# Layer one's opening of a hybrid decoder trunk: x's first tile after the spread coefficients, modulation ahead of the statistics, table widening first, squarings on GpSimd

## The chip, the cores and the metric

One Trainium2 chip, the program on 8 of its cores. Each core takes one prompt of the batch (2048 positions) and 16 of the 128 samples, with all weights; no core waits for another. The time is device microseconds of the slowest core.

## What is computed

Two layers. The opening of a layer is what the change touches:

```python
mod = (silu(c) @ w_ada + b_ada)                  # sh1, sc1, gt1, sh2, sc2, gt2
h = rmsnorm(x, g_norm1) * (1.0 + sc1) + sh1
proj = h @ w_in                                  # 5*D columns: u, v, S5 input, gate A, gate B
...
dt = exp(log_dt); a_bar = exp(lam * dt)          # S5: a diagonal complex state
b_bar = ((a_bar - 1.0) / lam) * b_mat            # per channel group of 16
bu = einsum(xs, b_bar); hs = associative_scan(a_bar, bu)
y = Re(einsum(hs, c_mat)) + d_skip * xs
```

The rest (chunked spatial gating, GLU, output projection, squared-ReLU MLP of 4*D, final norm) stays as it is.

## The kernel before

x lies transposed (features on partitions, 8 blocks of 128) in five tiles of columns: four of 416 and one of 400, whose last 16 columns are the samples. Weights pass through three slots of `wts` (8 blocks of 128 by 512, bf16) in a fixed order: modulation blocks 0 to 3, S halves 0 and 1, V half 0, modulation block 4, and so on. GpSimd issues them, each as two casting loads, after the slot's last user is done. It issues S half 1 only after x's tile 1 has landed, and V half 0 after tile 3.

Every engine's program is written out by hand, with semaphores between them; an engine works strictly in that order.

The opening of layer one, until about 160 us:
- SyncE issues c, x's tile 0, four small constants, the spread loads (eight loads that broadcast the coefficients in `acoef` over partitions, into `arena`), then x's tiles 1, 2, 3, each behind a landing.
- ScalarE issues the loads of lambda, B and C, computes exponentials and a sine for the coefficients, stores them to DRAM (`acoef`, four stores), and then squares x's tiles (`norm_squares`), takes the root of the statistics (`norm_root`), applies scale and shift (`norm_b`), and in between widens tables (`expand`: it writes a 128x512 table four times under masks).
- VectorE computes the coefficients (`coefficients`), squares them eight times (`square`, three times for the 8th power, five more for the 256th), makes the state tables (`("s", 1)`: the product with B, then one complex product per step `tau`) and the feature tables (`("c", 1)`, tables 0 to 7, in `GW`; table n+2 writes where table n lay, so it waits until ScalarE has widened that), adds the modulation bias (`modulation`), multiplies x's tiles by the root (`norm`), and copies S out of PSUM (`s_evac`).
- TensorE computes tile 0's statistics (`stat`), modulation blocks (`ada`), then S for each tile in 8 units, with the next tile's statistics after the fourth unit (the second, from tile 2 on). Modulation's four blocks follow tile 0's statistics.

A generator on each engine (`for_states`, `for_features`) makes the tables; `advance(g, n)` takes n steps of one. This interleaves them with x's work.

After that come the state sums (`states`), V, U, gates and so on, where TensorE is the busy engine; VectorE's `scan` uses the powers of the coefficients (`A8R`, `A8I`, `ABR`, `ABI` in `s5c`).

## Time and profile before

| | before |
|---|---|
| median of 3 runs | 2055.17 us (2052.17 to 2178.89) |
| profiled execution | 2054.78 us |
| its span, slowest core (2) | 2053.2 us |
| spans of the 8 cores | 2039.0 to 2053.2 us |
| TensorE busy | 1926.4 us, 94% |
| VectorE, ScalarE, GpSimd busy | 1233.3, 922.7, 156.0 us |
| TensorE busy from 0 to 58 us | 7.4 us |

The profile page gives busy time, the chain that ended last and the costliest groups; its trace gives each instruction with its start, its duration and what ended the idle time ahead of it. All rows below are of core 2. Spans on GpSimd are rough.

### The profile page before, as it was taken

Reading aid. Unit: us, or ns where it says so; the run is one execution under the profiler, and the core shown is the slowest. Engines: PE = TensorE matmul, PEld = TensorE weight load, DVE = VectorE, ACT = ScalarE, POOL = GpSimd, SP = SyncE. Lnnn points to the kernel's source line nnn. Section 1 sums busy time; section 2 is a strip of 40 time slices with the busy share of each in tenths; the row PEclk is TensorE's granted clock in tenths of the full one; section 3 lists DMA queues with packets and bytes.
Section 4 is the critical chain, followed back from the end, with each engine's and each line's share of the span. In section 5 each row is a group of like instructions: output and inputs, shape, how many; then the busy total and the mean of one; then the engine's idle time right before and its main releaser. Section 6 shows DMA issues by size and latency. Waiting matters only on the chain.

```text
span 2053.2 us, 38289 instructions; the slowest of 8 cores (2039.0 to 2053.2 us)
## 1 busy us (share of the span) xinstructions
PE 1926.4 (94%) x13577; PEld 1063.7 (52%) x13608; DVE 1233.3 (60%) x2671; ACT 922.7 (45%) x1871; POOL 156.0 (8%) x203
## 2 busy tenths in 40 slices
PE   1687999999999999999999899998999999999997
PEld 0244445554555555555555544554555555555554
DVE  6877888962664475576462588885366324343457
ACT  3865743454466334334066584445437530302113
POOL 1001101001000111011000100100000000000000
PEclk9889999999999999999999999999999999999998
DMA  9734544317541566776446321201753142222114
GB/s 182 165 102 95 66 60 57 63 56 145 91 112 27 84 107 120 124 134 112 74 144 163 55 43 22 42 26 59 153 123 82 21 63 42 42 41 37 27 21 166
DMA packets 156459, 171.87 MB, mean 84 GB/s; under 512 B 7728, under 2 KB 151216, under 8 KB 156144
## 3 DMA queue, kind: packets, MB, share of 16 engines
q0 software_dynamic: 91728, 99.40, 31.9%
q1 hardware_dynamic: 33184, 51.76, 7.9%
q10 hardware_dynamic: 31360, 18.26, 3.4%
q8 instruction: 113, 1.85, 0.4%
q14 instruction: 74, 0.61, 0.1%
HBM read 225.32 MB, written 32.96 MB: 126 GB/s over the span
## 4 chain that ended last, share of the span: by engine, by line
PE 75%; DVE 13%; issue 6%; ACT 3%; DMA 3%; DVEq 0%; POOL 0%; ACTq 0%; POOLq 0%; SPq 0%
PE ps L346 55%; PE ps L347 8%; DVE sb_arena L1267 8%; PE ps L494 3%; PE ps L565 3%; PE ps L587 2%; PE ps L474 2%; DVE sb_bB L1267 1%; DMA sb_wts<-w_ada 1%; PE ps L368 1%; DMA sb_wts<-w_in 1%; PE ps L357 1%; ACT sb_hb L1004 1%; DVE sb_bB L1502 1%; ACT sb_arena L669 0%
## 5 line engine op out<-in xcount | busy, mean ns | idle before, releaser
L346 PE MATMUL ps<-sb_hb,sb_wts 128*128 128x416 bf16 (+2 forms) x4461 | 902.0, 342 | 30.2 <-DVE sb_bA L1360 13.8
L346 PEld LDWEIGHTS ps<-sb_hb,sb_wts 128*128 128x128 bf16 x4480 | 432.2, 99 | 382.0 <-issue 50.3
L1334 DVE SCALAR_TENSOR_TENSOR sb_x<-ps,sb_mod,sb_x 128x416 f32<-128x416 f32 (+1 forms) x400 | 248.2, 642 | 161.4 <-PE ps L347 160.6
L346 PE MATMUL ps<-sb_bA,sb_wts 128*128 128x416 bf16 (+1 forms) x1680 | 332.3, 338 | 1.3 <-ACT sb_bA L1155 1.3
L346 PE MATMUL ps<-sb_bB,sb_wts 128*128 128x416 bf16 (+1 forms) x1680 | 332.3, 338 | 0.9 <-DVE sb_x L1334 0.9
L1039 ACT ACTIVATE sb_tb<-ps 128x416 bf16<-128x416 f32 (+1 forms) x320 | 157.1, 514 | 340.4 <-PE ps L347 320.7
L346 PEld LDWEIGHTS ps<-sb_bB,sb_wts 128*128 128x128 bf16 x1680 | 164.2, 98 | 129.6 <-issue 1.2
L346 PEld LDWEIGHTS ps<-sb_bA,sb_wts 128*128 128x128 bf16 x1680 | 163.8, 98 | 129.1 <-issue 1.5
L347 PE MATMUL ps<-sb_hb,sb_wts 128*128 128x416 bf16 (+3 forms) x640 | 218.1, 341 | 0.1
L1004 ACT ACTIVATE sb_hb<-sb_x 128x416 bf16<-128x416 f32 (+1 forms) x200 | 95.5, 535 | 173.4 <-DVE sb_x L1334 153.1
L1267 DVE TENSOR_TENSOR sb_arena<-sb_arena,sb_s5c 128x1024 f32<-128x1024 f32 (+2 forms) x152 | 150.3, 997 | 14.7 <-DVE sb_arena L1267 0.5
L1267 DVE TENSOR_TENSOR sb_bB<-sb_tb 128x416 bf16<-128x416 bf16 (+1 forms) x160 | 58.6, 373 | 139.2 <-ACT sb_tb L1039 138.9
L1267 DVE TENSOR_TENSOR sb_bA<-sb_tb 128x416 bf16<-128x416 bf16 (+1 forms) x160 | 59.0, 373 | 129.8 <-ACT sb_tb L1039 128.9
L1267 DVE TENSOR_TENSOR sb_aux<-sb_x,sb_aux 128x416 f32<-128x416 f32 (+1 forms) x160 | 89.4, 587 | 60.8 <-ACT sb_hb L1026 34.5
L494 PE MATMUL ps<-sb_wts,sb_hb 128*128 128x512 bf16 x500 | 113.4, 387 | 1.7 <-ACT sb_x L1053 0.6
L669 ACT ACTIVATE sb_aux<-sb_arena,sb_msk 128x256 bf16<-128x256 f32 x144 | 61.4, 496 | 100.3 <-DVE sb_arena L820 84.2
L1026 ACT ACTIVATE sb_hb<-sb_aux,sb_mod 128x416 bf16<-128x416 f32 (+1 forms) x160 | 101.3, 714 | 10.9 <-DVE sb_aux L1267 10.3
L1267 DVE TENSOR_TENSOR sb_arena<-sb_arena 128x448 f32<-128x448 f32 (+3 forms) x160 | 89.1, 563 | 16.2 <-DVE sb_arena L1267 0.9
L1267 DVE TENSOR_TENSOR sb_arena<-sb_x,sb_arena 128x512 f32<-128x512 bf16 x124 | 85.8, 692 | 12.9
L347 PEld LDWEIGHTS ps<-sb_hb,sb_wts 128*128 128x128 bf16 x640 | 63.1, 99 | 51.9 <-issue 2.3
L1267 DVE TENSOR_TENSOR sb_bB<-sb_bB,sb_tb 128x416 bf16<-128x416 bf16 (+2 forms) x240 | 87.7, 366 | 1.1 <-ACT sb_tb L1112 1.0
L1118 ACT ACTIVATE sb_x<-sb_arena 128x512 bf16<-128x512 f32 x64 | 42.5, 664 | 101.2 <-DVE sb_arena L1267 100.9
(158 smaller groups left out, 1740.8 us busy)
## 6 DMA issues: line engine op xcount, KB each, us to landing
sb_wts<-w_ff POOLq DMA_DIRECT2D x64, 512.0 KB, 8.5
sb_wts<-w_ada POOLq DMA_DIRECT2D x48, 512.0 KB, 10.2
sb_wts<-w_in POOLq DMA_DIRECT2D x40, 512.0 KB, 10.1
sb_x<-xT SPq DMA_DIRECT2D x8, 1664.0 KB, 18.8
sb_wts<-tctab POOLq DMA_DIRECT2D x16, 640.0 KB, 4.2
xs<-sb_x SPq DMA_DIRECT2D x4, 1664.0 KB, 6.2
sb_x<-xs SPq DMA_DIRECT2D x4, 1664.0 KB, 18.9
yT<-sb_x SPq DMA_DIRECT2D x4, 1664.0 KB, 6.2
```

The lines of the kernel that those rows point to most:

```text
L346: h.matmul(bank[:, 0:tn], lhsT=wts[:, s, k, 128 * mm:128 * mm + 128], rhs=bufk(src, k, t0, tn), start=(k == 0), stop=False)
L347: h.matmul(bank[:, 0:tn], lhsT=wts[:, s, 7, 128 * mm:128 * mm + 128], rhs=bufk(src, 7, t0, tn), start=False, stop=True).then_inc(mm_done.s ...
L474: ins = h.matmul(bq[q][:, 256 * ri:256 * ri + 256].rearrange("p (b c) -> p b c", b=16), lhsT=GW[p, k, 7 - j, ri, :], rhs=place(k, j, 1)[p, ...
L494: ins = h.matmul(bank[:], lhsT=hb[:, k * NT + i * 128:k * NT + i * 128 + 128], rhs=wts[:, s, k, :], start=(k == 0), stop=(k == 7))
L565: h.matmul(bank[:, 256 * (lo - 2 * b):512].rearrange("p (i b c) -> p i b c", i=n, b=16), lhsT=KTx[:, k % 4, tau, :], rhs=place(k, lo - tau ...
L669: return h.activation(out=out, in_=in_, func=AF.Identity, scale=msk[:, col:col + 1])
L1004: done(h.activation(out=bufk(hb, k, t0, tn), in_=xt(ti)[:, k, :], func=AF.Square), ("sq", N, ti, k))
L1026: done(h.activation(out=bufk(hb, k, t0, hc), in_=tmp[(8 * j + k) % 3][:, 0:hc], func=AF.Identity, scale=mod[:, sc + k, 0:1], bias=mod[:, s ...
L1039: done(h.activation(out=slot[:, 0:tn], in_=pst_of[name, l, m, ti][:, 0:tn], func=AF.Relu), (name, l, m, ti))
L1118: done(h.activation(out=Hst[:, :, :, :, i, :].rearrange("p g r a w -> p (g r a) w"), in_=now.rearrange("p (n w) -> p n w", w=2), func=AF.C ...
L1267: done(h.tensor_tensor(out=out, in0=in0, in1=in1, op=op), key)
L1334: done(h.scalar_tensor_tensor(out=x[:, m, 0:hc], in0=p[:, 0:hc], scalar=mod[:, gate + m, 0:1], in1=x[:, m, 0:hc], op0=ALU.mult, op1=ALU.ad ...
```

## The change

- `first_norm_and_s`: modulation blocks 0 to 2 stand ahead of tile 0's statistics on TensorE, block 3 behind.
- `coefficients` ends with the copies of the coefficients. The eight squarings become `powers()`, which VectorE calls for layer two alone; for layer one `first_powers()` does them on GpSimd, right after the issue of S half 0, with `bias_b` as scratch.
- Who needed the powers waits for GpSimd now (`scan`, `mixing_bias`); the spread loads and `advanced_samples` wait for the copies alone.
- SyncE: tile 0 of x is issued behind the spread loads and the landing of modulation block 0; `ident` and `gfin` behind tile 2, with a semaphore of their own, for which `v_finish` waits.
- ScalarE: the first widenings stand ahead of tile 0's squarings, and one widening between squarings and root, one between root and application.
- VectorE: four feature tables instead of two ahead of the modulation; one instead of two at two later places.

```diff
--- before.py
+++ after.py
@@ -403,9 +404,10 @@
 
         def first_norm_and_s():
             N = ("n1", 0)
+            for b in range(3):
+                ada(0, b)
             stat(N, 0)
-            for b in range(4):
-                ada(0, b)
+            ada(0, 3)
             slots = [weights(("S", 0, 0))]
             for ti in UP:
 
@@ -898,21 +901,25 @@
                 h.tensor_copy(out=s5c[:, i, :], in_=sml(12 + i)[:, 0:32]).then_inc(dve_done.sem, dve_done.one())
             h.tensor_copy(out=A8R, in_=a_r[:, 0:32]).then_inc(dve_done.sem, dve_done.one())
             h.tensor_copy(out=A8I, in_=a_i[:, 0:32]).then_inc(dve_done.sem, dve_done.one())
-            for _ in range(3):
-                square(A8R, A8I)
-            yield
-            last()
-            h.tensor_copy(out=ABR, in_=A8R).then_inc(dve_done.sem, dve_done.one())
-            h.tensor_copy(out=ABI, in_=A8I).then_inc(dve_done.sem, dve_done.one())
-            for i in range(5):
-                square(ABR, ABI)
-                if i == 1:
+            dve_done.now["copied", l] = dve_done.n
+
+        def powers():
+
+            for i in range(8):
+                if i == 3:
+                    last()
+                    h.tensor_copy(out=ABR, in_=A8R).then_inc(dve_done.sem, dve_done.one())
+                    h.tensor_copy(out=ABI, in_=A8I).then_inc(dve_done.sem, dve_done.one())
+                square(*((A8R, A8I) if i < 3 else (ABR, ABI)))
+                if i in (2, 4):
                     yield
             dve_done.now["powers", l] = dve_done.n
 
         for part, hf in parts:
             if part == "a":
                 yield from coefficients()
+                if l:
+                    yield from powers()
                 yield
             elif part == "s":
                 if l and hf:
@@ -933,7 +940,8 @@
                 yield
                 for tau in range(1, 9):
                     (sr, si), (o_r, o_i) = ((v[2], v[3]), (v[0], v[1])) if tau % 2 else ((v[0], v[1]), (v[2], v[3]))
-                    e.wait_ge(act_done, act_done.at(("wc", l, hf, tau - 2)))
+                    if tau > 1:
+                        e.wait_ge(act_done, act_done.at(("wc", l, hf, tau - 2)))
                     last()
                     cmul(o_r, o_i, sr, si, f[0], f[1], v[4], v[7], ("wc", l, hf, tau))
                     yield
@@ -1186,18 +1194,21 @@
         done(h.activation(out=cs_bf[:], in_=c_sb, func=AF.Silu), "cs")
         advance(coef_act(e, h, 0), 20)
         N = ("n1", 0)
-        norm_a(N, UP, 0)
         e.wait_ge(const_ld, const_ld.at("all"))
         for_states, for_features = first_act_s(e, h), first_act_c(e, h)
         advance(for_states, 2)
         advance(for_features, 1)
+        norm_squares(N, UP, 0)
+        advance(for_features, 1)
+        norm_root(N, UP, 0)
+        advance(for_features, 1)
         norm_b(N, UP, 0)
-        advance(for_features, 2)
+        advance(for_features, 1)
         norm_squares(N, UP, 1)
         advance(for_features, 1)
         norm_root(N, UP, 1)
         norm_b(N, UP, 1)
-        advance(for_features, 2)
+        advance(for_features, 1)
         norm_squares(N, UP, 2)
         advance(for_features, 1)
         norm_root(N, UP, 2)
@@ -1401,6 +1412,8 @@
                 e.wait_ge(tab_st[i], tab_st[i].at(("tc", l)))
             if l:
                 e.wait_ge(sp_st, sp_st.at(l - 1))
+            else:
+                e.wait_ge(pool_done, pool_done.at(("powers", 0)))
             last()
             done(h.tensor_copy(out=imag, in_=A8I))
             for ri in range(2):
@@ -1478,6 +1491,7 @@
             tt(wsm[:], wsm[:], tmask[:].unsqueeze(1).to_broadcast([128, 4, 128]), ALU.mult, ("wsm", l))
 
         def v_finish(l):
+            e.wait_ge(late_const, late_const.at("all"))
             e.wait_ge(act_done, act_done.at(("vq", l, 1, 16)))
             tt(vrs[:], vss[:, 0, :], vss[:, 1, :], ALU.add)
             last()
@@ -1606,18 +1620,18 @@
         advance(gen_dve(e, h, 0, [("a", 0)]), 20)
         for_states, for_features = gen_dve(e, h, 0, [("s", 1)]), gen_dve(e, h, 0, [("c", 1)])
         advance(for_states, 4)
-        advance(for_features, 2)
+        advance(for_features, 4)
         e.wait_ge(const_ld, const_ld.at("all"))
         for b in range(4):
             modulation(0, b)
         norm(N, UP, 0)
-        advance(for_features, 2)
+        advance(for_features, 1)
         s_evac(0, 0, 4)
         advance(for_features, 1)
         norm(N, UP, 1)
         advance(for_features, 1)
         s_evac(0, 4, 8)
-        advance(for_features, 2)
+        advance(for_features, 1)
         norm(N, UP, 2)
         s_evac(1)
         advance(for_states, 2)
@@ -1715,6 +1729,8 @@
         def mixing_bias(l):
             if l:
                 e.wait_ge(dve_done, dve_done.at(("mix", l - 1, 7, 4)))
+            else:
+                e.wait_ge(pool_done, pool_done.at(("powers", 0)))
             h.dma_start(out=bias_b[:].rearrange("p h t -> p (h t)"), in_=bsp[l].to_broadcast([128, 512])).then_inc(
                 cast_ld.sem, cast_ld.dma(("bias", l)))
 
@@ -1723,7 +1739,7 @@
             v = lambda t: t.rearrange("p (g r t) -> p g r t", g=32, r=2)
             bc = lambda f: f.unsqueeze(2).unsqueeze(3).to_broadcast([128, 32, 2, 16])
             e.wait_ge(h0_ld, h0_ld.at(l))
-            e.wait_ge(dve_done, dve_done.at(("powers", l)))
+            e.wait_ge(dve_done, dve_done.at(("copied", l)))
 
             e.wait_ge(mm_done, mm_done.at(("Q", l, 0, 0)))
             tt(v(hT13), v(h0f), bc(AR), ALU.mult)
@@ -1731,8 +1747,23 @@
             tt(v(h0f)[:, :, 0, :], v(hT13)[:, :, 0, :], v(hT24)[:, :, 1, :], ALU.subtract)
             tt(v(h0f)[:, :, 1, :], v(hT13)[:, :, 1, :], v(hT24)[:, :, 0, :], ALU.add, ("hT", l))
 
+        def first_powers():
+
+            t = [bias_b[:].rearrange("p h t -> p (h t)").bitcast(F32)[:, 32 * i:32 * i + 32] for i in range(3)]
+            e.wait_ge(dve_done, dve_done.at(("copied", 0)))
+            for i in range(8):
+                rr, ii = (A8R, A8I) if i < 4 else (ABR, ABI)
+                o_r, o_i = (A8R, A8I) if i < 3 else (ABR, ABI)
+                tt(t[0], rr, rr, ALU.mult)
+                tt(t[1], ii, ii, ALU.mult)
+                tt(t[2], rr, ii, ALU.mult)
+                tt(o_r, t[0], t[1], ALU.subtract)
+                tt(o_i, t[2], t[2], ALU.add, ("powers", 0))
+
         def after_issue(key):
             name, l, b = key
+            if key == ("S", 0, 0):
+                first_powers()
             if key == ("V", l, 0):
                 mixing_bias(l)
                 advanced_samples(l)
@@ -1761,19 +1792,22 @@
             return t3[:, :, t0:t0 + tn]
 
         h.dma_start(out=c_sb, in_=cT.rearrange("(k p) n -> p k n", p=128)).then_inc(cs_ld.sem, cs_ld.dma("cs"))
-        h.dma_start(out=xt(0), in_=cols(xT3, 0)).then_inc(x_ld[0].sem, x_ld[0].dma("first"))
-        for o, i in ((vec_sb[:], vecs.rearrange("l p n -> p l n")), (msk[:], msk_d), (ident[:], ident_d), (gfin_sb[:], gfin)):
+        for o, i in ((vec_sb[:], vecs.rearrange("l p n -> p l n")), (msk[:], msk_d)):
             h.dma_start(out=o, in_=i).then_inc(const_ld.sem, const_ld.dma("all"))
         e.wait_ge(ac_st, ac_st.at(0))
-        e.wait_ge(dve_done, dve_done.at(("powers", 0)))
+        e.wait_ge(dve_done, dve_done.at(("copied", 0)))
         for g in range(8):
             src = ac_d[0:1, 8 * g:8 * g + 8, :, :].rearrange("o k i n -> o (k i n)")
             h.dma_start(out=arena[16 * g:16 * g + 16, :], in_=src.to_broadcast([16, 2048])).then_inc(car_ld.sem, car_ld.dma(0))
+        e.wait_ge(w_ld[0], w_ld[0].at(("ada", 0, 0)))
+        h.dma_start(out=xt(0), in_=cols(xT3, 0)).then_inc(x_ld[0].sem, x_ld[0].dma("first"))
 
         e.wait_ge(w_ld[1], w_ld[1].at(("S", 0, 0)))
         h.dma_start(out=xt(1), in_=cols(xT3, 1)).then_inc(x_ld[1].sem, x_ld[1].dma("first"))
         e.wait_ge(w_ld[2], w_ld[2].at(("S", 0, 1)))
         h.dma_start(out=xt(2), in_=cols(xT3, 2)).then_inc(x_ld[2].sem, x_ld[2].dma("first"))
+        for o, i in ((ident[:], ident_d), (gfin_sb[:], gfin)):
+            h.dma_start(out=o, in_=i).then_inc(late_const.sem, late_const.dma("all"))
         e.wait_ge(x_ld[2], x_ld[2].at("first"))
         h.dma_start(out=xt(3), in_=cols(xT3, 3)).then_inc(x_ld[3].sem, x_ld[3].dma("first"))
 
```

The order in which SyncE issues its first loads, before the change. `sb_x<-xT` is a tile of x, `sb_arena<-acoef` the spread loads:

```order
L1763 DMA sb_aux<-cT 128x8x17
L1764 DMA sb_x<-xT 128x8x416
L1766 DMA sb_vec_sb<-vecs 128x2x96
L1766 DMA sb_msk<-msk 128x6
L1766 DMA sb_ident<-ident 128x128
L1766 DMA sb_gfin_sb<-gfin 128x8
L1771 DMA sb_arena<-acoef 16x2048 [waits ac_st,dve_done]
L1771 DMA sb_arena<-acoef 16x2048 x7
L1774 DMA sb_x<-xT 128x8x416 [waits w_ld1]
```

And of the change:

```order
L1794 DMA sb_aux<-cT 128x8x17
L1796 DMA sb_vec_sb<-vecs 128x2x96
L1796 DMA sb_msk<-msk 128x6
L1801 DMA sb_arena<-acoef 16x2048 [waits ac_st,dve_done]
L1801 DMA sb_arena<-acoef 16x2048 x7
L1803 DMA sb_x<-xT 128x8x416 [waits w_ld0]
L1806 DMA sb_x<-xT 128x8x416 [waits w_ld1]
```

Tile 0 of x moved from second place to the place behind the eight spread loads.

ScalarE, from the stores of the coefficients to the application of tile 0, before. `sb_hb<-sb_x` is a squaring of x, `expand` writes `sb_x` or `sb_bB` from a table, `sb_aux<-ps` and `sb_aux<-sb_aux` are the root, `sb_hb<-sb_aux,sb_mod` the application:

```order
L1004 ACTIVATE sb_hb<-sb_x 128x416 [waits x_ld0]
L1004 ACTIVATE sb_hb<-sb_x 128x416 x7
L1015 ACTIVATE sb_aux<-ps,sb_epsb 128x416 [waits mm_done]
L1017 ACTIVATE sb_aux<-sb_aux 128x416 [waits act_done]
L669 ACTIVATE sb_x<-sb_bA,sb_msk 128x32x16 [waits const_ld,sin_ld,dve_done]
L669 ACTIVATE sb_x<-sb_bA,sb_msk 128x32x16 x3
L669 ACTIVATE sb_x<-sb_tb,sb_msk 128x32x16 x4
L669 ACTIVATE sb_bB<-sb_hb,sb_msk 128x8x64 [waits dve_done]
L669 ACTIVATE sb_bB<-sb_hb,sb_msk 128x8x64 x3
L1026 ACTIVATE sb_hb<-sb_aux,sb_mod 128x416 [waits dve_done] x8
```

And of the change, from the first widening of a feature table on:

```order
L671 ACTIVATE sb_bB<-sb_hb,sb_msk 128x8x64 [waits dve_done]
L671 ACTIVATE sb_bB<-sb_hb,sb_msk 128x8x64 x3
L1012 ACTIVATE sb_hb<-sb_x 128x416 [waits x_ld0]
L1012 ACTIVATE sb_hb<-sb_x 128x416 x7
L671 ACTIVATE sb_bB<-sb_arena,sb_msk 128x8x64 [waits dve_done]
L671 ACTIVATE sb_bB<-sb_arena,sb_msk 128x8x64 x3
L1023 ACTIVATE sb_aux<-ps,sb_epsb 128x416 [waits mm_done]
L1025 ACTIVATE sb_aux<-sb_aux 128x416 [waits act_done]
L671 ACTIVATE sb_bB<-sb_hb,sb_msk 128x8x64 [waits dve_done]
L671 ACTIVATE sb_bB<-sb_hb,sb_msk 128x8x64 x3
L1034 ACTIVATE sb_hb<-sb_aux,sb_mod 128x416 [waits dve_done] x8
```

The squarings of tile 0 moved behind three widenings (two state tables, one feature table), and two more widenings stand between them and the application.

## Rows read from the trace of the kernel before

**Rows 1.** The page: span, and the chain that ended last, shares by engine.
```profile
span 2053.2 us, 38289 instructions; the slowest of 8 cores (2039.0 to 2053.2 us)
...
PE 75%; DVE 13%; issue 6%; ACT 3%; DMA 3%; DVEq 0%; POOL 0%; ACTq 0%; POOLq 0%; SPq 0%
```

**Rows 2.** TensorE's waits, 0 to 170 us: total us, times, longest.
```profile
PE ps L368 <- DVE sb_s5c L906: 23.6, 1, 23.6
PE ps L357 <- DMA sb_wts<-w_ada: 20.8, 3, 10.0
PE ps L346 <- DVE sb_bA L1360: 13.8, 3, 4.7
PE ps L346 <- DVE sb_aux L1267: 7.2, 1, 7.2
```

**Rows 3.** In order of time: start, duration, engine, line, operation, count [idle before <-releaser].
```profile
19.40 2.65 ACTq L689 DMA_DIRECT2D acoef<-sb_arena  x4
...
20.56 0.40 DVE L820 TENSOR_TENSOR sb_arena<-sb_s5c 128x32 f32<-128x32 f32 x3 [0.53 <-DVE sb_s5c L900]
...
28.04 1.90 DVE L820 TENSOR_TENSOR sb_bA<-sb_x,sb_s5c 128x512 f32<-128x512 f32 x3
...
29.05 4.62 SPq L1771 DMA_DIRECT2D sb_arena<-acoef  x8
...
47.16 2.56 ACT L669 ACTIVATE sb_bB<-sb_hb,sb_msk 128x512 bf16<-128x512 f32 x4 [10.12 <-DVE sb_hb L820]
47.18 1.29 DVE L820 TENSOR_TENSOR sb_arena<-sb_hb,sb_arena 128x512 f32<-128x512 f32 x2
...
50.99 0.49 DVE L1267 TENSOR_TENSOR sb_mod<-ps,sb_vec_sb 128x68 f32<-128x68 f32 x3
...
53.12 5.13 ACT L1026 ACTIVATE sb_hb<-sb_aux,sb_mod 128x416 bf16<-128x416 f32 x8 [3.39 <-DVE sb_aux L1267]
...
65.80 0.34 PE L347 MATMUL ps<-sb_hb,sb_wts 128*128 128x416 bf16 x1
...
67.43 1.49 POOL L1713 DMA_DIRECT2D sb_wts<-w_in  x2 [30.93 <-DMA sb_x<-xT]
...
78.29 0.40 SPq L1776 DMA_DIRECT2D sb_x<-xT  x1
78.46 2.59 PE L346 MATMUL ps<-sb_hb,sb_wts 128*128 128x416 bf16 x7 [7.20 <-DVE sb_aux L1267]
...
86.39 3.63 ACT L1004 ACTIVATE sb_hb<-sb_x 128x416 bf16<-128x416 f32 x8 [0.83 <-DMA sb_x<-xT]
...
97.67 5.09 ACT L1026 ACTIVATE sb_hb<-sb_aux,sb_mod 128x416 bf16<-128x416 f32 x8
```

**Rows 4.** The chain that ended last: start, duration, what (loads after 35 us).
```profile
35.74 21.25 DMA sb_wts<-w_in
57.06 9.84 DMA sb_x<-xT
```

**Rows 5.** Loads issued by 30 us: count, KB each, median us from issue to landing.
```profile
sb_x<-xT SPq DMA_DIRECT2D x1, 1664.0 KB, 21.3
...
acoef<-sb_arena ACTq DMA_DIRECT2D x4, 16.0 KB, 6.9
```

**Rows 6.** The last two spread loads: issue ns, first and last start, landing.
```profile
L1771 SPq DMA_DIRECT2D sb_arena<-acoef x2: 420/460/499, 32.7 to 33.2; - x2
DMA to landing us min/median/max: 8.8/9.1/9.4
```

**Rows 7.** Stretches: busy us by engine, TensorE's clock, DMA share, GB/s.
```profile
0.00:27.00 27.00, 3.37 (x8) 0.94 (x9) 12.13 (x72) 8.72 (x15) 5.33 (x11) 1.00 0.94 190
27.00:58.00 31.00, 4.08 (x129) 3.76 (x127) 25.93 (x52) 14.89 (x23) 2.98 (x4) 1.00 1.09 160
```

**Rows 8.** GpSimd's products, by form: count, busy us, mean ns.
```profile
L1693 POOL TENSOR_TENSOR sb_x<-sb_x,sb_s5c 128x1024 f32<-128x1024 f32 x4 | 7.6, 1910 | 125.4 <-DVE sb_x L1369 67.0 <-PE ps L474 58.1
...
L1693 POOL TENSOR_TENSOR sb_x<-sb_x 128x512 f32<-128x512 f32 x4 | 5.1, 1279 | 0.6
```

12 lines of the change are left out of this document (7 added, 5 removed).

## The prediction, made before the changed kernel ran

> **What bounds the kernel now.** I read the page first, then TensorE's waits up to 170 us, then the opening in order of time, then the landing times of its loads. The page shows a program bound by TensorE: it is 75% of the chain that ended last, in a span of 2053.2 us [rows 1]. So an edit of the opening can move the end only by moving the moment from which TensorE runs without gaps, near 160 us. The waits up to 170 us say what holds it back until then: 23.6 us ahead of the first statistics, 20.8 us for the modulation weights, 7.2 us ahead of the second half of S (the row names VectorE, but what comes in just then is the weights that GpSimd issued at 67.43, and SyncE issues the tile that waits for them at 78.29), and 13.8 us in three waits for VectorE's copies of S out of PSUM [rows 2, 3].
>
> Ordered by time [rows 3], two chains run side by side. The first is the loads: all that is issued early keeps the DMA engines busy until the first S weights land at 57.0 (35.74 + 21.25); their landing releases x's tile 1, whose landing 9.8 us later, at 66.9, lets GpSimd issue the second S weights (67.43), which land at 78.3, and TensorE resumes at 78.46 [rows 4]. The second is compute: x's tile 0, issued at the start, landed 21.3 us later [rows 5], its squarings follow, VectorE's tables run from 28.04, modulation follows the fourth modulation block at 50.99, and tile 0 is ready at 58.3 (53.12 + 5.13). From then to 66.1 TensorE has four S units and then waits for loads, so up to 78 us compute has slack behind the load chain. After 78 us the order is fixed by ScalarE and VectorE: tile 2 is normalised until 102.8, and three later tiles each end in a wait of about 4.6 us for VectorE's copies [rows 2].
>
> **The change, part by part.** *Squarings of the coefficients leave VectorE.* 40 small operations and two copies, from 20.56 to 28.04: 7.5 us of VectorE [rows 3]. The B and C state tables, 11.8 us of three products with ScalarE's widening between them, then run from about 20.5 to 33.5. But the feature tables after them wait for the coefficients spread over partitions (eight loads into `arena`). These were issued at 29.05, because the four stores they read back were issued from 19.40 to 22.0 and took 6.9 us each, and landed at 42.6 (33.2 + 9.4) [rows 3, 5, 6]; the old feature tables could start only after 42.7, when the state tables were through (28.04, three products of 3.9, one widening between). SyncE's wait on the powers was therefore not the last one. Both chains were level, and VectorE's 7.5 us turns into a wait for the spread loads. Price: nothing gained, or some 3 us if the stores, with two fewer queues beside them, land in about half their 6.9 us (an estimate; it can't exceed the 9.1 us between 33.5 and 42.6). I take nothing, since the weights still fill the engines.
>
> *x's tile 0 moves behind the spread loads.* The bytes ahead of the first S weights are the same (x's 1664 KB, five weight blocks, tables, spread loads), less 68 KB of `ident` and `gfin`. The DMA share was at or above 0.94 from the start to 58 us [rows 7], so these weights still land near 57, and tile 1, the second S weights (78.3) and tile 2 (86.4) with them. But tile 0 is now issued at about 33.7 and its bytes lie in SyncE's queue behind loads that land at 42.6. Lower end: 42.6 plus 8.1 us, the quicker of the two tiles that had little beside them (9.8, and 8.1 from 78.3 to 86.4), less a latency that may overlap, so about 50. Upper end: 57, when everything is in. A weight block is 1024 rows of 2 KB and tile 0 is 1024 rows of 1664 bytes; if both queues take turns by row they end together. I take 53. The Trainium skill (DMA: Bandwidth & Descriptors, section on queues, rings and completion order) says that each engine takes turns between the queues it has work for, a packet at a time; by that tile 0 would end with the first S block, nearer 55 than 50. In this trace the rows bear it out: tile 0, issued at the start, took 21.3 us beside two other queues, more than twice tile 1's 9.8.
>
> *What tile 0's landing holds.* ScalarE's new order is: widen feature table 0, square tile 0, widen 1, statistics' root, widen 2, apply tile 0. VectorE makes feature tables 0 to 3 ahead of the modulation, and table 3 reuses buffers that widening 1 reads. Let A be the end of the squarings: landing plus 3.6. Durations [rows 3]: a table 3.9, a widening 2.6, four modulations 1.5, a normalisation's application 5.1 and its first product 0.7, root 1.3. Then: widening 1 ends A+2.6, table 3 A+6.5, modulation A+8.0, applying tile 0 runs A+8.7 to A+13.8 (before: until 58.3). The root of tile 0 and the widening behind it are done by A+7.7 and fit inside. TensorE's four units take 7.8 us: A+21.6, and statistics 1.6: A+23.2. ScalarE meanwhile: widening 3, squarings of tile 1 (A+20.0), widening 4 (A+22.6), root A+24.5. VectorE: table 4, four copies behind TensorE (A+22.3), table 5 (A+26.2), applying tile 1 A+26.9 to A+32.0. ScalarE: widening 5, squarings of tile 2 (A+38.2), widening 6 (A+40.8), root 2 (A+42.1), widening 7 (A+44.7), applying tile 2 to A+49.8. Before, that ended at 102.8. With A = 53 + 3.6 = 56.6 it ends at 106.4: 3.6 us later, and below a landing of 49.4 nothing is lost, because the second S weights at 78.3 and TensorE's order then hold as before (tile 2's application started at 97.67). From tile 2 on both kernels issue the same work, so the 3.6 us stay.
>
> *Modulation ahead of the statistics on TensorE.* Three blocks of 1.0 us move ahead, and their weights come freed sooner: the fourth block is issued near 21 us in place of 28.6 and the first S block near 27 in place of 35.0. They only queue, since the engines are full. Worth nothing: cover is the full DMA share.
>
> *Squarings on GpSimd.* 40 operations after the first S issue (about 28 us), each waiting for the last; behind them stands the issue of the second S half, which waits for tile 1 at 66.9 anyway. The nearest rows: GpSimd's product of 128x512 takes 1.28 us, of 128x1024 1.91 us [rows 8]. The two products give 0.65 us as fixed part and 0.69 us at 32 columns; with 0.1 us for the wait, 32 us, ending at 60. From below, VectorE's own pace for them, 7.5 us. Both end before 66.9; it costs nothing up to 0.96 us each. I take the upper one. [...]
>
> `ident` and `gfin` move behind tile 2, needed only after 200 us: nothing. Layer two's squarings keep their order. Sum against the profiled execution: 2054.8 (its span 2053.2 plus 1.6) + 3.6 = 2058.4; that execution lies 0.4 us under the median of 2055.2, so 2058.5.
>
> **Rivals.** *Nothing moves:* the stores land 3 us sooner and tile 0 by 49.4; then 2055. For it: two fewer transfers share the engines at 20 us. Against: the spread loads took 6.9 to 9.4 us with only weights beside them. *Faster:* the first S block lands at 53 because the weights are queued 8 us sooner and tile 0 is held back by SyncE's queue; tile 1 and the second S half move by 4, but the end only if tile 0 is also in by 46. Price 4 us: 2051. Against: a DMA share that had no hole to fill. *Slower, by GpSimd:* the squarings on GpSimd wait for VectorE's operations, each 0.69 us: 1.4 us each while VectorE works, 0.8 while it waits. Some 15 fall into its waits and 25 do not: 12 + 35 = 47 us, from 28 to 75, and the second S weights land 8 us late, at 86. TensorE's four upper units then end near 94, where my forecast has it start tile 1 at A+32.1 = 88.7: 5 us, so 2064. It decides from 1.0 us per operation. The Trainium skill (GPSIMD Engine Reference, specifications) says that GpSimd shares its SBUF interface with VectorE and contends with operations that read two SBUF inputs, as nearly all tables here do. No row of this trace has the two side by side at small sizes.
>
> **How the numbers follow.** Forecast (tile 0 between 50 and 57, 1 to 7 us lost): 0.58. Nothing moves: 0.22. Faster by some us: 0.10. GpSimd late: 0.10. A change of over 2% is 41 us, about what a measurement of this kernel can tell; TensorE's four largest waits ahead of 160 us sum to 65 us [rows 2], and most of it stays behind the loads, so faster by over 2% has 0.01, slower 0.02, within 0.97. The range takes in the forecast's 1 to 7 us, GpSimd's case (2064) and most of the faster one, with some us between executions: 2051 to 2065.
>
> **What would show it.** In the changed kernel: spread loads land near 42, with VectorE idle from about 33.5 until then (wrong if below 39); tile 0 lands at 50 to 57 and ScalarE's first squarings wait for it (wrong if they start at the end of the first widening); the first S weights at 57, the second at 78; GpSimd's last squaring before 66; tile 2 applied until 106. Wrong too if the wait ahead of TensorE's work for tile 1's upper half grows, or if a gap opens after 160 us.

## The result, and the profile after

The changed kernel takes 2069.06 us (median of 4), the kernel before 2054.84 beside it: a ratio of 1.0065 [1.0053, 1.0077], or 13 us slower. Forecast was 2058.5 us in a range of 2051 to 2065; the time is 10.6 us over the forecast and 4 over the range. That it is within 2% was given 0.97. Some executions run some per cent slower on one or both groups of four cores; every ratio here leaves these out, and the one profiled execution of `mod_first` below was such a one.

The profiled execution took 2070.36 us. The page of the changed kernel, against [rows 1]:

```profile
span 2068.8 us, 38344 instructions; the slowest of 8 cores (2049.7 to 2068.8 us)
...
PE 74%; DVE 13%; issue 5%; ACT 4%; DMA 3%; ACTq 1%; DVEq 0%; SPq 0%; POOL 0%; POOLq 0%
```

The span grew by 15.6 us and the shares of the chain hardly moved. All cores are later, not one: their mean span went from 2045.7 to 2057.5 us.

TensorE's waits of core 6, the slowest, from 0 to 180 us (total, times, longest), against [rows 2]:

```profile
PE ps L358 <- DMA sb_wts<-w_ada: 32.3, 3, 19.9
PE ps L369 <- ACT sb_hb L1012: 21.5, 1, 21.5
PE ps L347 <- DVE sb_bA L1371: 13.8, 3, 5.2
PE ps L347 <- ACT sb_hb L1034: 12.1, 1, 12.1
PE ps L347 <- DVE sb_hb L822: 3.6, 1, 3.6
```

The modulation waits first now, the first statistics (L369) wait last and for ScalarE's squarings (L1012), and the 7.2 us ahead of the second half of S are gone. The opening in order of time, same core, against [rows 3]:

```profile
29.61 4.49 SPq L1801 DMA_DIRECT2D sb_arena<-acoef  x8
34.20 0.41 SPq L1803 DMA_DIRECT2D sb_x<-xT  x1
...
44.56 1.35 DVE L822 TENSOR_TENSOR sb_hb<-sb_x,sb_arena 128x512 f32<-128x512 f32 x2 [10.75 <-DMA sb_arena<-acoef]
...
49.04 2.56 ACT L671 ACTIVATE sb_bB<-sb_hb,sb_msk 128x512 bf16<-128x512 f32 x4 [19.49 <-DVE sb_hb L822]
...
56.06 3.63 ACT L1012 ACTIVATE sb_hb<-sb_x 128x416 bf16<-128x416 f32 x8 [4.47 <-DMA sb_x<-xT]
...
58.92 0.39 SPq L1806 DMA_DIRECT2D sb_x<-xT  x1
...
66.96 1.56 POOL L1727 DMA_DIRECT2D sb_wts<-w_in  x2 [17.12 <-DMA sb_x<-xT]
68.03 5.11 ACT L1034 ACTIVATE sb_hb<-sb_aux,sb_mod 128x416 bf16<-128x416 f32 x8 [0.88 <-DVE sb_aux L1278]
73.28 2.59 PE L347 MATMUL ps<-sb_hb,sb_wts 128*128 128x416 bf16 x7 [12.10 <-ACT sb_hb L1034]
...
76.10 0.37 SPq L1808 DMA_DIRECT2D sb_x<-xT  x1
...
105.36 5.09 ACT L1034 ACTIVATE sb_hb<-sb_aux,sb_mod 128x416 bf16<-128x416 f32 x8
```

VectorE waits 10.75 us for the spread loads (44.56), as the prediction has it. x's tile 0, issued at 34.20, lands at 56.0 (over the eight cores 53.3 to 56.6, median 54.8). The first S weights are in at 58.9, tile 1 at 66.4 (GpSimd issues the next load at 66.96), the second S half at 76.1. Core 2 of the kernel before had 78.3 there, but the median over the cores is 76.1 in both kernels. Tile 2 is applied until 110.45, where it was 102.76 on core 2 before [rows 3]: 7.7 us, and 7.7 in the medians too (108.9 against 101.2).

GpSimd's squarings, by form, 28 to 60 us (count, busy, mean ns, idle before):

```profile
L1707 POOL TENSOR_TENSOR sb_bias_b<-sb_s5c 128x32 f32<-128x32 f32 x24 | 7.9, 330 | 3.3
L1707 POOL TENSOR_TENSOR sb_s5c<-sb_bias_b 128x32 f32<-128x32 f32 x16 | 5.8, 361 | 2.6 <-POOL sb_s5c L1707 0.5
```

They run from 30.21 to 49.8, 0.49 us each with the waits between them, and end 17.1 us ahead of GpSimd's next load.

Behind the opening, TensorE's waits of core 6 from 510 to 1130 us:

```profile
PE ps L347 <- DVE sb_x L1345: 4.4, 1, 4.4
PE ps L347 <- DMA sb_wts<-w_ff: 2.8, 1, 2.8
PE ps L347 <- ACT sb_tb L1047: 0.4, 1, 0.4
```

and of core 2, the slowest of the kernel before, in the same stretch:

```profile
PE ps L346 <- DVE sb_x L1334: 0.9, 1, 0.9
```

This splits the 15.6 us between the slowest cores. The first matmul of layer one's states comes at 167.6 us (before 159.9), of layer two's at 1152.6 (before 1135.4). So 7.7 us are lost in the opening, 9.5 between the two, and 1.6 won back behind. The 9.5 are those two waits and more, as TensorE's rows in order of time show (core 6, changed kernel):

```profile
626.52 0.34 PE L348 MATMUL ps<-sb_hb,sb_wts 128*128 128x416 bf16 x1
629.70 2.35 PE L347 MATMUL ps<-sb_hb,sb_wts 128*128 128x416 bf16 x7 [2.85 <-DMA sb_wts<-w_ff]
631.85 0.55 PE L348 MATMUL ps<-sb_hb,sb_wts 128*128 128x416 bf16 x1
632.20 1.98 PE L347 MATMUL ps<-sb_hb,sb_wts 128*128 128x416 bf16 x7
634.02 0.34 PE L348 MATMUL ps<-sb_hb,sb_wts 128*128 128x416 bf16 x1
634.19 1.39 PE L347 MATMUL ps<-sb_hb,sb_wts 128*128 128x416 bf16 x7
...
878.86 2.34 PE L347 MATMUL ps<-sb_bB,sb_wts 128*128 128x416 bf16 x7 [4.44 <-DVE sb_x L1345]
...
883.35 1.39 PE L347 MATMUL ps<-sb_bB,sb_wts 128*128 128x416 bf16 x7
```

and the stretches around the first (us, busy by engine, granted clock, DMA share, GB/s):

```profile
629.00:634.00 5.00, 4.30 (x15) 1.99 (x16) 2.76 (x7) 4.09 (x9) 0.00 (x0) 0.66 0.77 121
634.00:639.00 5.00, 5.00 (x31) 2.82 (x29) 1.13 (x3) 1.88 (x4) 0.00 (x0) 1.00 0.00 0
```

A unit is eight matmuls of 416 columns that sum into one block of output. Behind a wait of 2.85 us two units take 4.49 us (629.70 to 634.19) in place of 2.81 (two of 1.40, as from 634.19 on). The granted clock is 0.66 over that stretch, so part of it at the lower level, 1.2 GHz. Behind the 4.44 us wait it is again 4.49 us for two units, at 0.72 over the stretch from 878 to 884. Each of the two waits costs 1.7 us on top of itself: 2.85 + 4.44 + 2 x 1.68 = 10.6, less the 0.9 that was there before. In the second TensorE waits for VectorE to add the MLP's output to x, which frees a block of output. Ahead of that addition VectorE itself waited, for a load of layer two (`Bic`, an input of its feature tables):

```profile
875.46 2.69 DVE L822 TENSOR_TENSOR sb_arena<-sb_arena 128x256 f32<-128x256 f32 x6 [7.79 <-DMA sb_arena<-Bic]
```

### The profile page after: what moved, and what is told of

Same layout as the page of the kernel before. It is cut to its first block, busy times and chain, and to the rows that moved or that the text cites. A ratio compares the mean times of both kernels' runs of the same rounds, so it can differ in the third digit from the quotient of the medians.

```text
span 2068.8 us, 38344 instructions; the slowest of 8 cores (2049.7 to 2068.8 us)
## 1 busy us (share of the span) xinstructions
PE 1928.3 (93%) x13608; PEld 1063.3 (51%) x13608; DVE 1228.7 (59%) x2629; ACT 922.4 (45%) x1871; POOL 169.8 (8%) x243
## 4 chain that ended last, share of the span: by engine, by line
PE 74%; DVE 13%; issue 5%; ACT 4%; DMA 3%; ACTq 1%; DVEq 0%; SPq 0%; POOL 0%; POOLq 0%
PE ps L347 55%; PE ps L348 8%; DVE sb_arena L1278 7%; PE ps L496 3%; PE ps L567 3%; PE ps L589 2%; PE ps L476 1%; PE ps L369 1%; DVE sb_bB L1278 1%; DMA sb_x<-xT 1%; DVE sb_arena L822 1%; DMA sb_wts<-w_ff 1%; PE ps L358 1%; DMA sb_arena<-Bic 1%; ACT sb_hb L1012 1%
## 5 line engine op out<-in xcount | busy, mean ns | idle before, releaser
L347 PE MATMUL ps<-sb_hb,sb_wts 128*128 128x416 bf16 (+3 forms) x4480 | 905.5, 342 | 33.6 <-DVE sb_bA L1371 13.8
L348 PE MATMUL ps<-sb_hb,sb_wts 128*128 128x416 bf16 (+3 forms) x640 | 218.6, 342 | 0.0
L1012 ACT ACTIVATE sb_hb<-sb_x 128x416 bf16<-128x416 f32 (+1 forms) x200 | 95.5, 535 | 166.9 <-DVE sb_x L1345 153.7
```

The source lines that it names most:

```text
L347: h.matmul(bank[:, 0:tn], lhsT=wts[:, s, k, 128 * mm:128 * mm + 128], rhs=bufk(src, k, t0, tn), start=(k == 0), stop=False)
L348: h.matmul(bank[:, 0:tn], lhsT=wts[:, s, 7, 128 * mm:128 * mm + 128], rhs=bufk(src, 7, t0, tn), start=False, stop=True).then_inc(mm_done.s ...
L1012: done(h.activation(out=bufk(hb, k, t0, tn), in_=xt(ti)[:, k, :], func=AF.Square), ("sq", N, ti, k))
```

## The experiments

Theory after the result: (a) the 7.7 us of the opening are tile 0's landing, 56.0 in place of 53; (b) what comes behind is a surcharge: the load of an MLP weight block and VectorE's wait for the second group of layer two's loads for its feature tables (eight spread loads and two of B), late by chance of how the cores stand to one another. Rival to (a): GpSimd's squarings or the order of modulation and statistics. Rival to (b): the changed work itself. Ratios are to the kernel before, on the same chip. "States' start" is the first matmul of layer one's states, the median over the eight cores of the profiled execution: 158.3 before, 166.1 in the changed kernel (165.5 and 165.6 in two more executions of it).

### The opening

**x's tile 0 second on SyncE again**, the rest of the change kept.

```diff
         h.dma_start(out=c_sb, ...
+        h.dma_start(out=xt(0), in_=cols(xT3, 0))...
...
-        e.wait_ge(w_ld[0], w_ld[0].at(("ada", 0, 0)))
-        h.dma_start(out=xt(0), in_=cols(xT3, 0))...
```

> The changed kernel with one thing undone: x's tile 0 is issued in second place on SyncE again, as before; all else stays as changed. Theory (the late landing of tile 0 costs the time): tile 0 lands near 23 us, its squarings start when the first feature table is widened (about 50 to 52 us, in place of 56.1), they end at A = 54 to 56, tile 2 is applied until A + 49.8 = 104 to 106 us (before 102.8, changed 110.5), the states start at 160 to 163 us and the time is 2055 to 2060 us. Rival (the new order of tables on VectorE and ScalarE costs it, whenever tile 0 lands): tile 2 is applied until 109 us or later and the time stays at 2066 us or more.

1.0032 [1.0019, 1.0045], 2059.5 us; states' start 159.8. Half of the loss goes, and 6.3 of the opening's 7.8 us. So the landing is worth 6 to 7 us in both. But 6.6 us of the loss stay (3.9 to 9.2 by the interval), of which the states' start has 1.5. The first squarings now wait for the first widening, not for a load (core 2):

```profile
44.15 1.36 DVE L822 TENSOR_TENSOR sb_hb<-sb_x,sb_arena 128x512 f32<-128x512 f32 x2 [7.20 <-DMA sb_arena<-acoef]
...
48.63 2.56 ACT L671 ACTIVATE sb_bB<-sb_hb,sb_msk 128x512 bf16<-128x512 f32 x4 [15.80 <-DVE sb_hb L822]
51.10 3.61 ACT L1012 ACTIVATE sb_hb<-sb_x 128x416 bf16<-128x416 f32 x8
```

**Tile 0 between**: issued at 20.2 us, ahead of the spread loads.

> The changed kernel with SyncE's issue of tile 0 just ahead of the wait for the coefficient stores, so at about 20 us, behind modulation block 0 and in front of the spread loads. Theory: tile 0 lands at 35 to 42 us, ahead of the first widening, so its own landing costs nothing; but in SyncE's queue the spread loads lie behind it and land 0 to 5 us later (44 to 49), and the end of the squarings, A, is their landing plus 11: 55 to 60 us, tile 2 applied until 105 to 110, states start at 161 to 166 us: 2060 to 2067 us, between x_second and the change. Rival (the order of the two does not matter for the spread loads, each queue entry takes its turn): 2058 to 2060 us, like x_second.

1.0039 [1.0024, 1.0054], 2063.5 us; states' start 163.5. Tile 0 took 19.3 us to land on core 2, the squarings start at 52.70, and the first feature table starts 1 to 2 us later than in the changed kernel (45.75, median 45.6 against 43.9). Between the two, as expected.

**Squarings on GpSimd alone**, in the kernel before.

```diff
-            for _ in range(3):
-                square(A8R, A8I)
...
+            if key == ("S", 0, 0):
+                first_powers()
```

> The kernel before with one part of the change: layer one's squarings on GpSimd, the spread loads waiting for the copies alone. Theory: VectorE is through with the state tables at about 35 us and then waits for the spread loads, which land at 42 to 45 us as before; the rest keeps its times, GpSimd ends before tile 1 has landed: 2053 to 2057 us. Rival (GpSimd's operations and VectorE's slow one another, or the spread loads land earlier by what SyncE no longer waits): over 2060 us in the first case, under 2052 in the second.

1.0015 [1.0002, 1.0027], 2057.9 us; states' start 155.4. The opening gains 2.9 us and the time does not, it is 3 us longer: the slowest core of the profiled execution starts its states at 158.5 and ends at 2055.7. GpSimd costs the opening nothing, and the gain doesn't reach the slowest core; where the 3 us go was not found.

**Squarings back on VectorE**, with tile 0 second; the spread loads wait for them again.

```diff
-                if l:
-                    yield from powers()
+                yield from powers()
...
-            if key == ("S", 0, 0):
-                first_powers()
```

> The changed kernel with tile 0 of x in second place on SyncE (as in the run x_second, 2059.5 us), and in addition layer one's squarings back on VectorE, the spread loads waiting for them again. Theory (the spread loads' landing at 42 to 45 us, not VectorE, starts the feature tables): the state tables end at 42.7 us in place of 34, the feature tables start at 43 to 45 as in x_second, and neither the states' start (160 us) nor the time (2058 to 2061 us) moves. Rival (VectorE's 7.5 us count): the states start 3 to 8 us later, 2062 to 2067 us.

1.0032 [1.0009, 1.0054], 2059.3 us; states' start 160.0: the same as with GpSimd. The feature tables start after a wait for the spread loads either way (core 2):

```profile
43.21 1.29 DVE L822 TENSOR_TENSOR sb_hb<-sb_x,sb_arena 128x512 f32<-128x512 f32 x2 [1.80 <-DMA sb_arena<-acoef]
```

7.20 us of wait became 1.80, and the start moved by 0.9.

**Modulation ahead of the statistics, alone**, in the kernel before.

```diff
+            for b in range(3):
+                ada(0, b)
             stat(N, 0)
-            for b in range(4):
-                ada(0, b)
+            ada(0, 3)
```

> The kernel before with one part of the change: on TensorE the modulation blocks 0 to 2 stand ahead of tile 0's statistics. Theory: nothing, as the DMA engines are full and the weights only queue earlier; the statistics now wait for block 2 (44.4 us in place of 23.6), so the root of tile 0 on ScalarE, and with it all that stands behind it there (the widening of the state tables, which VectorE's next tables wait for), comes at 46 us in place of 28.6. By that ScalarE's order costs: first widening at 49 in place of 32, tile 2 applied until 110 to 118 us, 2064 to 2072 us. Rival (cover holds, as there is slack until 78 us): 2053 to 2057 us.

1.0089 [1.0064, 1.0113]: the largest loss of all. Of its trace I use only the opening. ScalarE waits 21.70 us for the statistics until 47.21, and widens the state tables, which stand behind the root in the order of before, only then (core 4):

```profile
47.21 1.28 ACT L1016 ACT_TABLE_LOAD   x1 [21.70 <-PE ps L368]
```

The states' start is 172.1.

**Statistics ahead of the modulation again**, with tile 0 second: the other half of that pair.

```diff
-            for b in range(3):
-                ada(0, b)
             stat(N, 0)
-            ada(0, 3)
+            for b in range(4):
+                ada(0, b)
```

> The changed kernel with two parts undone: x's first tile is again SyncE's second load, and TensorE does the tile's statistics ahead of the modulation blocks, as before. What is left of the change: squarings on GpSimd, feature tables widened ahead of the tile, small loads moved behind. With the first tile second but the modulation first the time was 2059.5 and 2059.3 us (with squarings on VectorE), 4 to 5 us above the kernel before. Theory A (these 4 us are the widening of feature tables ahead of the tile's squarings, which then wait until 49 to 52 us): the same 2058 to 2061. Theory B (they are the modulation ahead of the statistics): 2054 to 2056. By A the first statistics also still start after 47 us, since ScalarE's order decides.

1.0076 [1.0058, 1.0093], 2067.1 us; states' start 168.1. Both theories missed in the time: this edit costs 8.3 us of opening against `x_second`. TensorE's waits and GpSimd's loads (core 4):

```profile
PE ps L369 <- DVE sb_arena L821: 50.5, 1, 50.5
```

```profile
55.53 1.48 POOL L1726 DMA_DIRECT2D sb_wts<-w_ada  x2 [48.83 <-PE ps L358]
56.99 1.50 POOL L1726 DMA_DIRECT2D sb_wts<-w_in  x2
```

The squarings of tile 0 stand behind the first widening (49.87 here), so statistics ahead of the modulation hold all of TensorE until then, its weight buffers come free at 55 us, and the first S weights are issued at 57.0 in place of 34.4. So "modulation ahead of the statistics" harms with ScalarE's old order and is needed with its new one: the two edits belong together.

**The second S half without its wait for x's tile 1**, on the kernel with the squarings on GpSimd.

```diff
-            if key == ("S", 0, 1):
-                e.wait_ge(x_ld[1], x_ld[1].at("first"))
```

> pool_only (the kernel before with layer one's squarings on GpSimd) without GpSimd's wait for x's tile 1 ahead of the second half of the S weights: both are in flight from 57 us on. If the load chain (first S weights, tile 1, second S weights, each after the last) bounds the opening, the second half lands near 72 in place of 76 to 78, tile 1 later (72 in place of 66), tile 2 follows sooner, and the states start 1 to 4 us sooner than in pool_only (155): 2050 to 2056 us. If tile 1's later landing costs what the weights gain: same or up to 3 us later.

1.0018 [1.0007, 1.0029], 2060.7 us; states' start 159.6, 4.2 us later than with the wait. Tile 1 and the weights are then in flight together (10.9 and 11.6 us to landing on core 2). In the time nothing shows (1.0015 with the wait), but nothing is gained by leaving it out either.

### Behind the opening

**The changed kernel again**, twice. First:

> The changed kernel, profiled once more. Of its 14 us the opening explains 8 (the states start at 166 in place of 158 us, median of the cores). The rest came in the first profile from a weight load of layer one's MLP that landed 13.3 to 14.0 us after its issue near 615 us on five cores (5.7 to 9.5 before), and TensorE needs it after 11 to 12. Theory (two neighbouring cores, 0 and 1, 2 and 3 and so on, slow one another when they issue it within about 1 us): in this execution again the states start at 164 to 168 us, and late landings (13 us or more) are found in those pairs alone whose issues lie within 1.2 us. Rival (the change itself makes that load slow): 13 us or more on most cores whatever the distance within a pair. Time 2066 to 2070 us.

1.0068 [1.0043, 1.0093], 2068.3 us, states' start 165.5. Core 6 again ends last, with a wait of 4.8 us at 877 us:

```profile
876.58 2.58 PE L347 MATMUL ps<-sb_bB,sb_wts 128*128 128x416 bf16 x7 [4.82 <-DVE sb_x L1345]
```

No core waits over 1 us at 629 here: the pairs of cores issue that load 1.6 us or more apart, and it lands after 11.0 us at most. So whether it lands late in close pairs alone was not put to the test, but the loss is there without any late landing of it. Then, beside `after_hold` and `hold_light` below:

> The changed kernel unchanged, beside the two above on one chip: 2067 to 2070 us; single waits of 1 to 5 us near 629 or 870 us on some cores, not the same ones as before, since they follow the cores' distances.

1.0060 [1.0032, 1.0088]; the profiled execution took 2061.1 us, the others 2067.0 to 2072.8. Its slowest core has only one such wait (core 0, 510 to 1130 us):

```profile
PE ps L347 <- DMA sb_wts<-w_ff: 3.0, 1, 3.0
PE ps L347 <- DVE sb_x L1345: 0.2, 1, 0.2
```

The waits change core and kind from execution to execution, the loss stays.

**A delay of 8 us on VectorE** ahead of tile 2's normalisation, in the kernel before, and then **one of 13 us**.

```diff
         advance(for_features, 2)
+        done(h.memset(smp[:], 0.0))
+        for _ in range(20):
+            last()
+            tt(smp[:], smp[:], smp[:], ALU.add)
         norm(N, UP, 2)
```

> The kernel before with 21 small dependent operations on VectorE (on the samples' scratch tile, about 8 us) ahead of tile 2's normalisation, so that the opening ends some 8 us later by another cause than that of the change. It separates the two parts of the 14 us: if all that is lost comes from the opening, the time goes up by what the states start later, 6 to 9 us: 2061 to 2064 us. If a late opening costs more behind it (the cores come to the weight loads in step, and a load in the MLP of layer one comes late), it is 2066 us or more.

1.0030 [1.0017, 1.0044], 2060.4 us; states' start 161.5. Of 8 us put in, 3.2 reach the states. The time is 6.2 us longer (3.5 to 9.0 by the interval), so this doesn't tell whether a later opening costs more than itself; the slowest core of the profiled execution starts its states 4.4 us later than the slowest of before (164.3 against 159.9) and has no wait over 0.5 us between 510 and 1130 us.

> The kernel before with 35 small dependent operations of VectorE (0.38 us each, about 13 us) ahead of the normalisation of tile 2, nothing else. It is the earlier delay of 8 us made longer: that one moved the states' start by 3.2 us in the median core and the time by 5.5. Theory (the downstream surcharge comes from cores being put at other distances, by any delay of the opening): the states start 7 to 10 us later (165 to 168) and the time rises by 8 to 15 us, 2063 to 2070, with single waits of TensorE of 1 to 5 us near 629 or 870 us on some cores. Rival (the surcharge belongs to the change, not to a late opening): the time rises by just what the states' start does, within 1 us, and no such wait is found.

With 34 additions: 1.0061 [1.0041, 1.0080], 2065.3 us; states' start 169.5. The opening is 11.2 us later and the time 12.5 by the ratio, so the surcharge is about 1 us and inside the interval. The rival is nearer to this than the theory: a later opening alone doesn't bring 6 us. The single waits are there, but smaller (core 4, the slowest, 510 to 1130 us; the first at 874 us, the second at 629):

```profile
PE ps L346 <- DVE sb_x L1334: 2.5, 1, 2.5
PE ps L346 <- DMA sb_wts<-w_ff: 0.9, 1, 0.9
```

**VectorE's first product on layer two's spread coefficients held back by one step**, in the changed kernel.

```diff
                 if l:
                     yield
                     yield
+                    if hf == 0:
+                        yield
                 e.wait_ge(cin_ld, cin_ld.at((l, hf)))
```

(and the same third `yield` in ScalarE's part)

> The changed kernel with one difference: in layer one's MLP, VectorE's and ScalarE's steps that build layer two's first feature tables are each held back by one more step (four units, about 5.6 us), so that VectorE's first product on the freshly spread coefficients does not stand, still waiting for its loads, ahead of the residual additions that TensorE needs. In the changed kernel VectorE waited there 5.5 to 8.2 us and TensorE then up to 4.4 us near 879 us, on the slowest core. Theory (the slowest core's loss behind the opening is made of such waits, which long load times turn up): no wait of TensorE for the residual addition is over 0.6 us near 870 us on any core, and the slowest core ends 2 to 5 us earlier: 2064 to 2067 us against the changed kernel's 2069. Rival (the wait is made up for later, or the slowest core is bound by something after it): the same 2068 to 2070.

1.0074 [1.0040, 1.0107]. The hold was put at the wrong group: what waits near 870 us is the second (`hf` 1), and both its loads and its product moved by 5.7 us. VectorE waited up to 9.2 us there, TensorE 2.2 on core 0. This run says nothing on the question.

**The same, with half a weight block.**

```diff
+                kk = 2 if key == ("fu0", 0, 1) else 4
-                h.dma_start(out=wts[:, s, 4 * j:4 * j + 4, :], ...
+                h.dma_start(out=wts[:, s, 4 * j:4 * j + kk, :], ...
```

This leaves out half of the block's rows: TensorE multiplies by what the buffer held before, so the outputs are not the reference's, while its work stays the same.

> The same, and also the load of the MLP's second weight block of layer one brings only half of its rows (the other half of the buffer keeps old weights, so this block's products are not the reference's; TensorE does the same work on it). In the changed kernel this load landed 13.3 to 14.0 us after its issue on five cores, and TensorE waited 2.4 to 3.1 us at about 629 us; in the kernel before it landed in 7.1 to 9.5 us and no core waited. Theory (the opening's 8 us grow to 14 because these two waits are added on the slowest cores): no wait at 629 us and none at 870, start of layer two's states minus start of layer one's back to the before kernel's 973 to 976 us on every core, and the time at 2060 to 2063 us. Rival (other things make up the rest): 2066 or more.

1.0054 [1.0036, 1.0072], 2063.9 us. The wait at 629 us is gone on every core, those near 876 stay (3.3, 3.1, 2.2, 2.0 us), and so does nearly all of the loss: the rival.

**The hold at the right group** (`if hf:`).

> The changed kernel with VectorE's and ScalarE's steps of layer two's second group of feature tables held back by one more step (four units, 5.7 us) behind the issue of their loads; the earlier run held back the first group, so the second group's loads moved with its product. Theory (this wait is part of what is lost behind the opening): VectorE waits at most 3 us for the second group's loads near 870 us, TensorE's waits for the residual addition there are under 0.6 us on every core, and the time is 2 to 4 us under the changed kernel's of this call. Rival (it is made up for later): the same as the changed kernel's within 1 us.

1.0055 [1.0034, 1.0075], 2067.4 us, against 1.0060 for the changed kernel beside it. No wait near 870 us is left on any core, and the time is the same: the rival. The slowest core is the one whose weight load comes late (core 3):

```profile
PE ps L347 <- DMA sb_wts<-w_ff: 3.3, 1, 3.3
```

**Hold and lighter weight load.**

> The same hold, and the second weight block of layer one's MLP brings only half of its rows (its products are not the reference's; TensorE's work is the same), so that it lands in time. Theory (both waits together are what the changed kernel loses behind its opening, beyond the 8 us by which its states start later): no wait over 0.8 us between 510 and 1130 us on any core, the stretch from the start of layer one's states to that of layer two's 973 to 976 us on every core, and the time 4 to 6 us under the changed kernel's of this call. Rival: less than 2 us under it.

1.0030 [1.0018, 1.0042], 2062.6 us: 3 thousandths under the changed kernel, 5 to 6 us, as the theory had it. The interval overlaps with that of the changed kernel beside it ([1.0032, 1.0088]) by 1 thousandth, and not with its first ([1.0053, 1.0077]). Of the slowest core, 5, from 510 to 1130 us:

```profile
PE ps L347 <- ACT sb_tb L1051: 1.3, 2, 1.0
PE ps L347 <- DVE sb_x L1349: 0.4, 1, 0.4
```

One wait of 1.0 us is left where none over 0.8 was expected, and the stretch between the two layers' states is 975 to 979 us, not 973 to 976. What remains of the loss, 6 to 7 us, is the states' start (165.2, 6.9 us later than before). The hold alone gave 1.0055 and the lighter weight load with the other waits left in (`both_off`) 1.0054, so neither wait alone is what the changed kernel loses: taken away singly they leave some 4 us of loss behind the opening, taken away together about none. As the profiled execution of the changed kernel in this group took only 2061.1 us, this rests on the ratios, and on few executions.

**Can the opening's gain be kept?** Squarings on GpSimd in the kernel before, with the hold.

> The kernel before with the squarings on GpSimd (which alone moved the states' start 2.9 us forward in the median core and gave 2057.9 us, no better than before) and the hold of the second group of feature tables. Theory (what is gained at the opening is lost again in single waits of the slowest core): 2050 to 2054, at or a little under the kernel before. Rival (the slowest core is bound elsewhere, in layer two's states): 2055 to 2058, as without the hold.

1.0001 [0.9990, 1.0011], 2055.6 us beside 2055.2: the kernel before, to a thousandth. No version here beats it.

## Why the prediction was wrong

- *VectorE's 7.5 us turn into a wait for the spread loads*: right in the changed kernel. The wait is 10.75 us, and `powers_dve` against `x_second` shows no difference in time. In the kernel before, the same edit brought the states' start 2.9 us forward (`pool_only`), with nothing gained in the time.
- *First S weights near 57, second half at 78, tile 2's load with it*: 58.9 and 76.1 on core 6, medians 57.4 and 76.1. Right within 2 us.
- *Tile 0 at 53 (50 to 57)*: a term sized too low. It landed at 56.0 on core 6 and at 53.3 to 56.6 over the cores. I took the middle between bounds where the row of tile 0 at the start (21.3 us beside two other queues, against tile 1's 9.8) spoke for the upper one. The Trainium skill (DMA: Bandwidth & Descriptors, section on queues, rings and completion order) says that each DMA engine takes turns between the queues it has work for, a packet at a time. The trace agrees: tile 0 and the S block beside it are in at 56.0 and 58.9 us.
- *Tile 2 applied until A + 49.8*: with A = 59.7 this gives 109.5, measured 110.45. The chain holds; its 3.6 us became 7.7 on core 6 by the landing (3.1) and about 1 us of small differences (in the medians the landing is 1.8 us over the 53). `x_second` shows the landing: 6.3 of 7.8 us go with it.
- *Modulation ahead of the statistics, worth nothing*: the sum came out, the reason did not. I counted only when weights are issued. What the edit does depends on ScalarE's order: +13.8 us of the states' start when alone, and 8.3 us lost when it is taken out of the new order. Together with the tables it costs the remaining 1.5 us (`x_second`).
- *Squarings on GpSimd cost nothing*: right; 0.49 us each with the wait, against the 0.79 taken (0.69 and 0.1). While VectorE worked, three of them in a row took up to 2.1 us, while it waited 1.0; the rival's 1.4 us each did not come.
- *"From tile 2 on both kernels issue the same work, so the 3.6 us stay"*: the step that failed. One of the prediction's own signs of being wrong came, a gap in TensorE's work after 160 us. The same work is issued, but 5 to 6 of the 13 us came 460 to 710 us later, in single waits of the slowest core: for a weight load near 629 us, for VectorE near 870, or for both, each of 2.85 us and more with 1.7 us or more on top at the lower clock. I had summed one core's chain and never asked what its neighbour does.

So of the 10.6 us by which the forecast is off, 4.2 lie in the opening (7.8 in place of 3.6) and the rest behind it, and only the first part has a cause that an experiment shows. The second part doesn't follow the lateness of the opening. `x_second` and `powers_dve` start their states 1.5 and 1.7 us later than the kernel before and are 6.6 us slower each; `pool_only` starts them sooner and is 3 us slower; `delay_long` starts them 11.2 us later and pays 1.3 on top. What the changed kernel has that brings these waits stays open.

The weight load near 629 us is the second half of an MLP block, issued between 600 and 620 us. Its landing in fifteen traces, by the time between the issues on the two cores of a pair (0 and 1, 2 and 3, 4 and 5, 6 and 7), each counted from its core's start:

| distance | pairs | later core: issue to landing | earlier core |
|---|---|---|---|
| changed kernel, first profile, 0.0 to 1.2 us | 4 | 13.3 to 14.0 us | 7.9 to 13.7 us |
| other runs, 0.2 to 1.3 us | 7 | 11.4 to 14.2 | 7.2 to 8.9 |
| other runs, 1.5 to 2.5 us | 13 | 9.3 to 13.7 | 7.1 to 7.7 |
| kernel before, 2.9 to 4.4 us | 4 | 7.8 to 9.5 | 7.1 to 7.5 |
| other runs, 2.7 us and more | 32 | 7.2 to 10.8 | 6.9 to 7.8 |

The block must be in about 11 us after that issue for TensorE not to wait. Within 2.5 us of its partner 17 of 24 later cores had it in after more than 11 us, beyond that none of 36. With the cores paired in any other fixed way (0 with 2, 1 with 3, and so on) the distance sorts little: 16 to 30% of the later cores within 2.5 us, 10 to 17% beyond. The wait near 870 us goes the same way in the fourteen traces that have neither the hold at that group nor the slow execution of `mod_first`: where the two cores of a pair issue the last of the group's loads (B's) up to 5.6 us apart (29 pairs), the later core's TensorE waits 0.5 to 4.8 us; where they are 5.9 us or more apart (27 pairs), at most 0.8.

That the neighbour's loads are the cause is argued from these distances: no run moved one core of a pair alone, and that two cores of a pair start together is assumed, as the times count from each core's own start. Still open is whether the changed opening puts the pairs nearer to one another or only its first profile did (in the load near 629 us `after_again` has them 1.6 to 5.7 us apart, `after_third` 1.2 to 9.8); `delay_long` starts its states later still, has its pairs 1.5 to 10.3 us apart, and pays nearly nothing.

## What to carry to other kernels

Sum an edit of the opening at the place where the busy engine starts to run without gaps, and then look whether a later load was within 1 or 2 us of being late: there some 5 us can come on top, on another core than the one that was summed. Where two waits stand in line on different cores, take both away before judging either: here the time moved by about 1 us with each alone, which is within the noise, and by 5 to 6 with both. Work whose place two engines' orders depend on (here statistics against modulation on TensorE, tables against squarings on ScalarE) is to be moved in both orders or in none, and each order tried with the other. Holding back a tile's load to let small ones pass is free only while it lands before its reader needs it; by the prediction's sum that was 49.4 us here, and it landed at 56.

## What was not expected of the hardware

A load of 512 KB that lands in 7.1 to 9.5 us in the kernel before, where the neighbouring core's stands 2.9 to 4.4 us away, took 11.4 to 14.2 us on the later core where it stood within 1.3 us. After a wait of 2.85 us TensorE's next two units took 4.49 us in place of 2.81 at a granted clock of 0.66, and the same after one of 4.44 us, while after a wait of 0.86 us in the kernel before the next seven matmuls took 1.39 us, the usual time:

```profile
863.39 1.39 PE L346 MATMUL ps<-sb_bB,sb_wts 128*128 128x416 bf16 x7 [0.86 <-DVE sb_x L1334]
```

Of a delay of 8 us on VectorE in the opening only 3.2 reached the states, of one of 13 us 11.2.
